# A hybrid decoder step on one core: sample outputs by column tiles, norm roots in PSUM, zero-padded rotary keys

## What was changed

The samples' part of the outputs, q times the state, was made as 4-column matmuls, one for each sequence and half of the values, with the state as the weights. Now the 32 sample queries are the weights, four sequences' states run side by side in four column tiles into the bank of the state terms, ScalarE copies the result to SBUF, and two matmuls with a 0/1 selection pick each token's own sequence. The roots of the closing norms go to PSUM instead of SBUF. The freed SBUF holds two copies of the prompt's rotary keys, each with the other half of its rows zero, made by GpSimd, so that the rotary scores contract over 128 rows.

```diff
+        krz_off = pos[0]
         rstd_y = keep("rstd_y", [P, 2, HALF])
         ssq = keep("ssq", [P, 2, HALF])
...
+        krz = at("krz", krz_off, [P, 2, SEQ])
...
+        rstd_p = px[:, 2:4, 0:HALF]
...
+                if p == P_UK:
+                    pool.wait_ge(sq_used, SQ_BASE[7])
+                    pool.wait_ge(stat_ps, sums_before(7))
+                    pool.wait_ge(ck_norm, KC)
+                    pool.wait_ge(rot_done, 3)
+                    pool.wait_ge(w_lo, P_UK + 1)
+                    for half in range(2):
+                        own, other = slice(ROPE * half, ROPE * half + ROPE), slice(ROPE * (1 - half), ROPE * (1 - half) + ROPE)
+                        g.memset(krz[other, half, :], 0.0).then_inc(kz_done, 1)
+                        pool.wait_ge(kz_done, 2 * half + 1)
+                        g.tensor_copy(krz[own, half, :], krf[own, 0:SEQ]).then_inc(kz_done, 1)
+                        pool.wait_ge(kz_done, 2 * half + 2)
...
-                fn(rstd_y[:, 1, :], rstd_y[:, 1, :], ACT.Exp, scale=-0.5).then_inc(rstd_done, 1)
+                fn(rstd_p[:, 1, :], rstd_y[:, 1, :], ACT.Exp, scale=-0.5).then_inc(rstd_done, 1)
...
             def output_stat(n):
                 act.wait_ge(s_upd, n + 1)
-                fn(junk[:], o_bank_g[:, 0:DV], ACT.Square, accum_out=ostat[:, 0, n:n + 1]).then_inc(ors, 1)
+                if n >= 2:
+                    act.wait_ge(ot_ps, n - 1)
+                fn(on[:, n % 2, :], o_bank_g[:, 0:DV], ACT.Square, accum_out=ostat[:, 0, n:n + 1]).then_inc(ors, 1)
...
+            def sample_products(h):
+                act.wait_ge(os_ps, 2 * h + 1)
+                fn(flat(ev[:]), dss_bank_g, ACT.Copy).then_inc(os_done, 1)
...
             def sample_states(h, g):
-                dve.wait_ge(os_ps, h + 1)
                 dve.wait_ge(dss_ps, NSEQ // 2 * h + g + 1)
...
-                v.scalar_tensor_tensor(out=tb[:, ch % 2, tok], in0=y[:, ch, tok], scalar=col(gain[0], gain[1] + ch),
-                                       in1=flat(rstd_y[:])[:, tok], op0=ALU.mult, op1=ALU.mult).then_inc(t_done, 1)
+                y_, r_ = by_rstd(y[:, ch, :], tok)
+                v.scalar_tensor_tensor(out=by_rstd(tb[:, ch % 2, :], tok)[0], in0=y_, scalar=col(gain[0], gain[1] + ch),
+                                       in1=r_, op0=ALU.mult, op1=ALU.mult).then_inc(t_done, 1)
...
+            def sample_products(h):
+                pe.wait_ge(st_in[h % 3], 16 * (h // 3 + 1))
+                if h:
+                    pe.wait_ge(ss_upd, NSEQ * h)
+                for r in range(2):
+                    for j in range(4):
+                        last = mm(dss_bank_g[NS * j:NS * j + NS, r * DV:(r + 1) * DV], g_q[:, h, GW - NS:GW], St[h % 3][:, 4 * r + j, :],
+                                  start=True, stop=True, tile_position=(0, NS * j))
+                last.then_inc(os_ps, 1)
...
             def sample_outputs(h):
                 pe.wait_ge(sk_done, 2 * h + 2)
                 pe.wait_ge(og_done, 2 * turned_by(14 * h + 7))
-                pe.wait_ge(st_in[h % 3], 16 * (h // 3 + 1))
-                if h:
-                    pe.wait_ge(os_done, h)
+                pe.wait_ge(os_done, 2 * h + 1)
                 for e in range(2):
-                    c0 = P + NS + e * NS
-                    mm(sk_bank_g[:, c0:c0 + NS], vtok_s[:, h * DV + e * P:h * DV + (e + 1) * P], ams[:], start=True, stop=False, skip_group_check=True)
-                    for b in range(NSEQ):
-                        last = mm(sk_bank_g[:, c0 + b * TS:c0 + (b + 1) * TS], St[h % 3][:, b, e * P:(e + 1) * P],
-                                  g_q[:, h, GW - NS + b * TS:GW - NS + (b + 1) * TS], start=False, stop=b == NSEQ - 1, skip_group_check=True)
+                    out = sk_bank_g[:, P + NS + e * NS:P + 2 * NS + e * NS]
+                    mm(out, vtok_s[:, h * DV + e * P:h * DV + (e + 1) * P], ams[:], start=True, stop=False, skip_group_check=True)
+                    for r in range(2):
+                        last = mm(out, ev[:, r, e * P:(e + 1) * P], osel[:, r, :], start=False, stop=r == 1, skip_group_check=True)
                 last.then_inc(os_ps, 1)
             def state_terms(h, g):
                 k = NSEQ // 2 * h + g
                 pe.wait_ge(sk_done, 2 * h + 2)
-                if k:
+                pe.wait_ge(os_done, 2 * h + 1)
+                if g:
                     pe.wait_ge(ss_upd, 2 * k)
...
             def scores(n):
...
-                half = slice(ROPE * (h % 2), ROPE * (h % 2) + ROPE)
                 mm(sc_bank[n % 4][:, 0:keys], q[:, h, qb * P:(qb + 1) * P], kn[:, h, 0:keys], start=True, stop=False)
-                mm(sc_bank[n % 4][:, 0:keys], q[half, 8 + h // 2, qb * P:(qb + 1) * P], krf[half, 0:keys],
+                mm(sc_bank[n % 4][:, 0:keys], q[:, 8 + h // 2, qb * P:(qb + 1) * P], krz[:, h % 2, 0:keys],
                    start=False, stop=True).then_inc(sc_ps, 1)
...
+            pe.wait_ge(kz_done, 4)
             scores(0)
```

More of the change, by code:

```diff
@@ L166, in trunk_program @@
         am = at("am", GT + 16384, [P, 2, P])
-        on = at("on", Z + 101344, [P, 2, DV])
+        on = at("on", Z + 99168, [P, 2, DV])
+        osel = at("osel", Z + 101344, [P, 2, NS])
         kdt = at("kdt", Z + 103392, [P, 2, P])
@@ L171, in trunk_program @@
         osr = at("osr", Z + 106464, [P, H_G, NS])
-        junk = at("junk", Z + 106976, [P, DV])
-        ostat = at("ostat", Z + 108000, [P, 3, 16])
-        ams = at("ams", Z + 108192, [P, NS])
+        ev = at("ev", Z + 106976, [P, 2, DV])
+        ostat = at("ostat", Z + 109024, [P, 3, 16])
+        ams = at("ams", Z + 109216, [P, NS])
         a_h = at("a_h", Z, [P, FC, NT], F32R)
@@ L288, in trunk_program @@
             "sc_ps", "mx_done", "pe_done", "pn_done", "pt_ps", "pt_done", "pv_ps", "mh_done", "ml_done"))
-        ids_in = sem("ids_in")
+        ids_in, kz_done = sem("ids_in"), sem("kz_done")
         pg_ready = [sem(f"pg_ready{k}") for k in range(len(pages))]
@@ L311, in trunk_program @@
         SK_AT = {14 * h + 3: h for h in range(H_G)}
+        SQ_AT = {14 * h + 4: h for h in range(H_G)}
         SO_AT = {14 * h + 7: h for h in range(H_G)}
@@ L421, in trunk_program, with by_rstd @@
         last_t = AHEAD * halved(7)
+        rstd_p = px[:, 2:4, 0:HALF]
+        def by_rstd(ap, tok):
+            if tok == first:
+                return ap[:, first].unsqueeze(1), rstd_p[:, 0:1, :]
+            if tok == second:
+                return ap[:, second].unsqueeze(1), rstd_p[:, 1:2, :]
+            return halves(ap), rstd_p
         block = ctx.enter_context(nc.Block())
@@ L453, in _ @@
             for dst, src in ((wgk2[:], io["w_gk2"]), (tri[:], io["consts"][:, 384:512]), (smask[:], io["consts"][:, 512:544]),
-                             (bmask[:], io["consts"][:, 544:552]), (reset[:], io["reset"])):
+                             (bmask[:], io["consts"][:, 544:552]), (reset[:], io["reset"]),
+                             (osel[:], io["consts"][:, 1096:1160].rearrange("p (r t) -> p r t", r=2))):
                 sp_.dma_start(dst, src).then_inc(gla_in, 16)
@@ L683, in last_squares @@
                 act.wait_ge(h_rstd, 2 * halved(n) - 1)
-                fn(rstd_y[:, 0, :], rstd_y[:, 0, :], ACT.Exp, scale=-0.5).then_inc(h_rstd, 1)
+                fn(rstd_p[:, 0, :], rstd_y[:, 0, :], ACT.Exp, scale=-0.5).then_inc(h_rstd, 1)
                 if gain is not None:
@@ L759, in turned_outputs @@
                        scale=col("gla_norm", e)).then_inc(og_done, 1)
+            def sample_products(h):
+                act.wait_ge(os_ps, 2 * h + 1)
+                fn(flat(ev[:]), dss_bank_g, ACT.Copy).then_inc(os_done, 1)
             def sample_outputs(h):
-                act.wait_ge(os_ps, h + 1)
+                act.wait_ge(os_ps, 2 * h + 2)
                 fn(os_[:, 2 * h:2 * h + 2, :], sk_bank_g[:, P + NS:P + 3 * NS].rearrange("p (e t) -> p e t", e=2), ACT.Copy).then_inc(os_done, 1)
             def sample_rstd():
-                act.wait_ge(os_done, H_G)
+                act.wait_ge(os_done, 2 * H_G)
                 fn(os2[:], os_[:], ACT.Square).then_inc(os_done, 1)
-                act.wait_ge(os_ps, H_G + 1)
+                act.wait_ge(os_ps, 2 * H_G + 1)
                 fn(osr[:], sk_bank_g[:, 0:P].rearrange("p (h t) -> p h t", h=H_G), ACT.Ln, scale=1.0 / DV, bias=col("eps")).then_inc(os_done, 1)
-                act.wait_ge(os_done, H_G + 2)
+                act.wait_ge(os_done, 2 * H_G + 2)
                 fn(osr[:], osr[:], ACT.Exp, scale=-0.5).then_inc(os_done, 1)
@@ L798, in _ @@
                         turned_outputs(u_ - 1)
+                if s in SQ_AT:
+                    sample_products(SQ_AT[s])
                 if s in SO_AT:
@@ L1056, in _ @@
                     add_square(ch, ch == 0, 0)
-            dve.wait_ge(gla_in, 80)
+            dve.wait_ge(gla_in, 96)
             def by_chunk(t_):
@@ L1155, in sample_keys @@
                 if h:
-                    dve.wait_ge(os_ps, h)
```

(20 more changed lines are left out.)

## What the kernel has to compute

```python
# layer 0, every sample sequence has its own state S (4 heads, 128 x 256)
o = jnp.einsum('bhts,bhsv->bhtv', A, vc) + jnp.einsum('bhtk,bhkv->bhtv', qe, S)
# layer 1, scores of the prompt: no-position part plus rotary part (128 and 64 rows)
s = (jnp.einsum('bqhr,bkr->bhqk', qa, ckv) + jnp.einsum('bqhd,bkd->bhqk', qr, kr)) * scale
# after each sub-layer
x = x + rmsnorm(f, gain)          # f * rsqrt(mean(f*f) + eps) * gain
```

## Baseline

| what | value |
|---|---|
| time of the profiled execution / its span | 1594.86 us / 1592.9 us |
| TensorE matmul busy, share of the span | 1510.6 us, 95% |
| VectorE / ScalarE / GpSimd busy | 808.0 / 515.3 / 639.4 us |
| chain that ended last: TensorE, VectorE, issue | 83%, 7%, 6% |
| chain: the sample-output matmuls L1761, the rotary scores L1961, the products L1223 | 1.1%, 1.1%, 1.0% |
| gated attention, 143 to 259 us: TensorE busy, granted clock | 114.74 of 116 us, 0.90 |
| prompt attention, 857 to 933 us: TensorE, VectorE busy, granted clock | 73.74, 51.25 of 76 us, 1.00 |
| plain stretch on the chain: 294 matmuls of L1582 from 275.85 us | 37.20 us (0.127 us each) |

### One profiled run, no edit

How to read it: one execution, slowest core, us unless ns; L and a number is a source line. 1 busy time by engine, 2 the same in 40 slices (tenths; PEclk the granted TensorE clock), 3 DMA queues, 4 the chain that set the end, 5 groups by cost and what they waited for, 6 DMA issues and landing times.

```text
span 1592.9 us, 31111 instructions
## 1 busy us (share of the span) xinstructions
PE 1510.6 (95%) x11724; PEld 1384.2 (87%) x11724; DVE 808.0 (51%) x1198; ACT 515.3 (32%) x875; POOL 639.4 (40%) x537
## 2 busy tenths in 40 slices
PE   6999998979999999998999999998979999999996
PEld 6899998969999999997886556665969999999996
DVE  4731345576666653325647744443476655663224
ACT  5333234252222222223422444443242222222211
POOL 3332111426566564432331034441325656655334
PEclk9999998999999999999999999999989999999998
DMA  4232222212222223223131069981212222222221
GB/s 152 84 116 80 85 88 80 80 58 79 92 79 92 83 93 101 81 96 129 58 100 43 1 199 287 278 261 48 80 45 87 84 92 80 91 89 99 91 95 57
DMA packets 56022, 159.90 MB, mean 100 GB/s; under 512 B 7985, under 2 KB 25906, under 8 KB 54658
## 3 DMA queue, kind: packets, MB, share of 16 engines
q1 hardware_dynamic: 49794, 137.79, 26.3%
q0 software_dynamic: 6144, 20.98, 4.5%
HBM read 150.69 MB, written 8.05 MB: 100 GB/s over the span
## 4 chain that ended last, share of the span: by engine, by line
PE 83%; DVE 7%; issue 6%; ACT 2%; POOL 2%; POOLq 0%; ACTq 0%; DVEq 0%
PE lin L1582 62%; PE lin L1990 4%; PE px L2066 2%; PE px L2030 2%; PE lin L1961 1%; PE px L1978 1%; PE px L1761 1%; PE px L2034 1%; DVE tb L1223 1%; POOL w_l L561 1%; PE px L1772 1%; PE px L1998 1%; DVE x L1229 1%; PE lin L1960 1%; PE px L1647 1%
## 5 line engine op out<-in xcount | busy, mean ns | idle before, releaser
L561 POOL TENSOR_TENSOR w_l<-w_raw,w_h 128x1024 fp32r<-128x1024 f32 (+1 forms) x142 | 383.8, 2704 | 371.7 <-ACT w_h L644 253.9
L1582 PE MATMUL lin<-xg_h,w_h 128*128 128x272 f32 x2112 | 466.7, 300 | 44.2 <-DVE xg_l L1047 27.1
L1582 PE MATMUL lin<-xg_l,w_h 128*128 128x272 f32 x2112 | 447.9, 290 | 0.0
L1582 PE MATMUL lin<-xg_h,w_l 128*128 128x272 f32 x2112 | 446.6, 290 | 0.0
L1582 PEld LDWEIGHTS lin<-xg_h,w_h 128*128 128x128 f32 x2112 | 339.5, 191 | 56.3 <-DVE xg_l L1047 20.6
L1582 PEld LDWEIGHTS lin<-xg_l,w_h 128*128 128x128 f32 x2112 | 341.2, 191 | 0.3
L1582 PEld LDWEIGHTS lin<-xg_h,w_l 128*128 128x128 f32 x2112 | 337.8, 191 | 0.0
L651 ACT ACTIVATE w_h<-w_raw 128x1024 fp32r<-128x1024 f32 (+1 forms) x104 | 117.3, 1128 | 233.4 <-PE lin L1582 233.4
L556 POOL TENSOR_TENSOR w_l<-w_raw,w_h 128x1024 fp32r<-128x1024 f32 (+2 forms) x33 | 83.9, 2543 | 207.2 <-ACT w_h L644 207.2
L1582 PE MATMUL lin<-a_h,w_h 128*128 128x272 f32 x704 | 150.5, 290 | 0.0
L1582 PE MATMUL lin<-a_l,w_h 128*128 128x272 f32 x704 | 148.7, 287 | 0.0
(11 more groups left out here) (304 smaller groups left out, 1929.0 us busy)
## 6 DMA issues: line engine op xcount, KB each, us to landing
w_raw<-w SPq DMA_DIRECT2D x139, 512.0 KB, 3.6
w_raw<-w SPq DMA_DIRECT2D x32, 704.0 KB, 4.1
pages<-cache SPq DMA_DIRECT2D x128, 160.0 KB, 3.8
pages<-cache POOLq DMA_DIRECT2D x128, 160.0 KB, 3.7
St<-state SPq DMA_DIRECT2D x4, 1024.0 KB, 5.5
gla_s<-St SPq DMA_DIRECT2D x4, 1024.0 KB, 3.9
w_raw<-w SPq DMA_DIRECT2D x4, 576.0 KB, 3.7
x<-x_t SPq DMA_DIRECT2D x4, 544.0 KB, 7.0
```

What stands on the lines that cost most here:

```text
L561: g.tensor_tensor(w_l[:, p % 2, 0:n], w_raw[:, p % 2, 0:n], w_h[:, p % 2, 0:n].bitcast(F32), ALU.subtract).then_inc(w_lo, 1)
L1582: last = mm(lin[:, 2 * out_set + half, 0:HALF], w[:, slot, (w0 + k) * P:(w0 + k + 1) * P], v[:, ch, half * HALF:(half + 1) * HALF], start= ...
```

## Forecast, written ahead of the run

TensorE was taken as the limit where the change acts; savings of 17 us (gated attention), 6 (padding), 4 and perhaps 1.5 (norms) came to 28, shaded to 26, giving 1567 us, range 1558 to 1579.

## On the chip

The edit saved 1.7% of the run time.

The changed kernel takes 1566.32 us (median of 4 runs, 1565.22 to 1566.83) against 1592.72 us for the kernel before on the same chip (4 runs, 1590.54 to 1595.03): a ratio of 0.983, 95% interval 0.9818 to 0.9842, or 26.4 us less. The profiled execution has a span of 1564.5 us (a span runs from the first to the last instruction). These are the head lines of its page.

A forecast was written before the change was run, and what follows sets the result against it.

The forecast's parts named there:

- TensorE limits the stage: Gated attention, 143 to 259 us: TensorE is the limit, busy 114.74 of 116 us at a mean granted clock of 0.90.
- the first term: Gated attention: 17 us saved, 11 by replacing the four heads' narrow matmuls and 6 of lost clock regained.
- Padding the rotary scores: Prompt attention: 128-row rotary score pairs save 0.19 us in each of 32 blocks, 6 us; VectorE busy only 51 of 76.
- A root in PSUM: Closing norms: faster residual products give 4 us over three events on the chain, the final norm perhaps 1.5.
- The copies of keys, the load and the eviction: GpSimd's rotary key copies, the small extra load and ScalarE's eviction: claimed to fall into slack.
- The strongest way to slower: Gated attention: shared-bank products wait for VectorE, TensorE stalls some 8 us a head, kernel 1602 us; slower at 0.02.

## Review

### Why the prediction of 1567 us was right, and where its terms were not

The main cause of the 26.4 us is the gated-attention stage, where 128 matmuls of 4 columns gave way to column-tiled products and selections: 17.2 of the 28.4 us between the two profiled executions went there, and with the narrow matmuls alone put back the kernel took 17.8 us more than the changed one. About a third of the 17.2 is the narrow matmuls' own time, the rest the clock. In the kernel before, TensorE's granted clock fell to 0.50, the level of 1.2 GHz, during a head's two runs of sixteen narrow matmuls (0.81 in the window 150 to 152 us, 0.50 from 152 to 158), though TensorE was busy throughout, and was back some 4 us after the runs had ended at 154; every ordinary matmul in between took twice its time. With all the narrow matmuls kept but spread four or six at a time among ordinary ones, the stage took 111.3 us at the full clock, against 121.0 with the two runs back to back and 105.4 with the column tiles. What it is in a run of narrow matmuls that lowers the clock, no run here shows.

That the terms add up to the measured time is partly luck: in each of the three, two errors offset one another.

- *TensorE limits the stage, and the first term is 17 us.* Right in sum, mis-sized within. The prediction took 11 us from the narrow matmuls' stretches on the chain (17 to 6 us) and 6 of the 8.5 us of lost clock that it saw behind them. Measured, the stretches went from 17.0 to 7.6 us, so 9.4: a column-tiled product took 0.063 us where 0.058 was priced, and a selection 0.11, not the estimated 0.07. The matmuls behind them gave back the other 7.8, as no lowered clock was left. By cause the split is further off, as 2.9 of the 17.0 us were themselves run at the lowered clock (the second run of the first head took 3.08 us in place of 1.76): own time is 5.9 us, the clock the other 11.3 of 17.2 (the missing clock of the stage before, added up over its windows, is 11.8).
- *Padding the rotary scores saves 0.19 us in each of 32 blocks, 6 us, since VectorE is busy only 51 of 76 us.* The size came out, 5.7 us in the trace and 5.8 with the 64 rows alone put back; the reason given for it failed, and that the size held is luck. Padding freed TensorE of more: the transposition behind each score fell from 0.26 to 0.11 us as well, so that TensorE's pieces of a head add up to 7.6 us (2.17 of values, 4.32 of scores, 1.1 of ten transpositions) where they took 8.95. That would be 1.35 us a head, nearly 11 in all. The period only fell to 8.20, as the softmax on VectorE and ScalarE became the longer chain. With the mask left out of the softmax, which takes work from VectorE alone, it was 7.91. VectorE's busy share of two thirds did not mean that it had room: on the chain of the changed kernel the operations of a block follow one another on ScalarE, VectorE and TensorE.
- *A root in PSUM saves 4 us in three openings (the products and adds behind a closing norm) and 1.5 us in the tail.* The sum of 5.5 us was right (2.4 and 3.15 measured), both parts were not. The lengthening of an operation beside GpSimd's weight split did not go away in the openings, it passed to the next operation with two operands in SBUF: products 1171 to 494 ns, adds 429 to 748. With these adds reading PSUM too they took 431 ns, and each opening was 0.6 us shorter. In the tail 14 products of the last norm fell from 708 to 489 ns in the mean and one of 544 columns from 1274 to 769; the tail gave twice what was allowed for it. The rows before show the mechanism: GpSimd's split ran from 324.69 to 327.04 us, and the first of two products that began at 325.49 lasted 1.85 us, to 0.3 us behind the split's end. The Trainium skill, "SBUF — State Buffer", "Who interferes with whom", says that a VectorE instruction with two SBUF inputs contends with a GpSimd instruction that reads SBUF, that issue order decides which of two is blocked, and that a VectorE instruction with at most one SBUF input, outside the modes that use both of its ports, does not contend. The trace agrees, with 1.85 us for the product that began inside the split and 494 and 431 ns for the operations that read PSUM.
- *The copies of keys, the load and the eviction fall into slack.* Right: GpSimd made the copies from 808.3 to 810.7 us of the changed kernel, which keeps the same lead of 17.98 us over the kernel before from the panel at 783.91 to the one at 829.67. The load had landed at 14 us, and its first use came at 149. The eviction lies in the stage of gated attention, where TensorE is idle no longer than before.
- *The strongest way to slower, TensorE stalling 8 us a head for the shared bank.* It did not happen: TensorE is idle 2.3 us of the stage before and after.
- Not foreseen: 1.5 us lost in one panel, 0.75 us won in sample attention and 0.7 us ahead of the stage. Their sum is zero within 0.1 us. The terms came to 28 us and were shaded to 26 for no stated reason; measured it is 28.4 between the profiled executions and 26.4 between the medians.

### What to carry to other kernels

Price a run of tiny matmuls with what stands behind it on the chain: here the ordinary matmuls behind them, at half the clock, lost nearly 9 us (11.8 of missing clock less the 2.9 within the narrow runs), more than the 5.9 that the tiny ones themselves took over their replacement, and spreading the same instructions won back most of it. Before a saving on the busiest engine is multiplied out, add up its pieces over one period and compare with the other engines' chain over the same period, not with their busy share: here 7.6 us of pieces met a chain of 8.20. Where one operation is freed from contention, look at which operation is next to meet it.

### What the runs showed of the hardware that was not expected

A panel of 48 ordinary matmuls ahead of the latent attention, behind a stretch in which TensorE waited for VectorE (busy 7.06 of 10.2 us), took 7.80 us at a granted clock of 0.78 in the changed kernel's profiled execution and 6.27 us at 1.00 in the kernel before. It follows none of the changed parts: it was 7.8 with the 64 rows put back, with the samples' outputs alone and with the adds reading PSUM, and 6.27 with the narrow outputs put back, with them spread and with the mask left out. What decides it was not tried; it moves single spans by 1.5 us.
